# Moving parked tensors in pieces, and ending all split-block units inside the five-slot rotation

### What does this kernel compute?

```python
def conv_ffn(h, w_in, conv_w, conv_b, w_out):
    s = h.shape[1]
    u = h @ w_in                                    # 2048 -> 2 * 5632
    up = jnp.pad(u, ((0, 0), (CONV_WIDTH - 1, 0), (0, 0)))
    c = conv_b
    for j in range(CONV_WIDTH):
        c = c + conv_w[j] * up[:, j:j + s]
    g, val = c[..., :D_FF], c[..., D_FF:]
    return (jax.nn.gelu(g, approximate=True) * val) @ w_out   # 5632 -> 2048

for layer in range(DEPTH):
    ...                                             # mix = attention of this layer
    x = x + rms_norm(mix, post_gain)
    f = conv_ffn(rms_norm(x, ffn_norm_pre[layer]), ffn_w_in[layer], ffn_conv_w[layer],
                 ffn_conv_b[layer], ffn_w_out[layer])
    x = x + rms_norm(f, ffn_norm_post[layer])
```

### What was edited?

Each move of x becomes four moves of 512 columns. On the way out they are issued behind the used steps 1, 3, 5 and 7 of the up projection, the keys and the values of the first FFN behind 9 and 11; ScalarE awaits them just before it writes the first sums into their place, and no longer ahead of all later splits. On the way back each quarter is issued when the two units of the second half that read the sums in its place are used up. Keys and values come back behind 16 and 24 steps of SKV and no longer right behind x. In the second half of the down projection eight plain steps instead of four follow the first tile's last, so its last unit ends at entry 109 of 120 instead of 113, which is within the 100 entries of the five-slot rotation.

```diff
--- before.py
+++ after.py
@@ -64,7 +64,7 @@
 
 
 LEADS = (CUT, 5)
-REST, TAIL = 3, 4
+REST, TAILS = 3, (4, 8)
 
 
 def out_order():
@@ -85,7 +85,7 @@
     ks = range(PAIRS, FSTEPS)
     for half in range(2):
         first, second = ([(2 * half + j, k) for k in ks] for j in range(2))
-        between = first[LEADS[half]:-REST] + second[:-TAIL]
+        between = first[LEADS[half]:-REST] + second[:-TAILS[half]]
         for step in first[:LEADS[half]]:
             plain(*step)
         unit_starts.append(len(entries))
@@ -98,7 +98,7 @@
         for step in first[-REST:]:
             plain(*step)
         ends.append(len(entries))
-        for step in second[-TAIL:]:
+        for step in second[-TAILS[half]:]:
             plain(*step)
         ends.append(len(entries))
     return entries, raws, ends, unit_starts, unit_ends
@@ -130,6 +130,7 @@
 
 OUT_SLOTS, OUT_USERS = out_slots()
 UNITS = 2 * PAIRS
+PAIR_ENDS = [e + 1 for e in range(OUT_ENDS[1], OSTEPS) if OUT_ENTRIES[e][0] == "even"]
 
 
 MEMA, MEMA_T = 0, 0
@@ -280,7 +281,7 @@
         s4_lo = at("s4_lo", [P, PAIRS // 2, 256], F32R, KVB0 + 4 * KB)
         km_kept = nc.dram_tensor("km_kept", (P, MH * M), F32, kind="Internal").ap()
         vm_kept = nc.dram_tensor("vm_kept", (P, MH * M), F32, kind="Internal").ap()
-        x_kept = nc.dram_tensor("x_kept", (P, TT * D), F32, kind="Internal").ap()
+        x_kept = nc.dram_tensor("x_kept", (P, TT, D), F32, kind="Internal").ap()
 
         y_f = at("y_f", [P, TT, D], F32, XT0)
         fold_kept, fold_now = y_f[:, :, 1536:2048], y_f[:, :, 1024:1536]
@@ -686,32 +687,43 @@
                 pool.wait_ge(step_used, step)
                 pool.dma_start(dst[:, :], vec[name].partition_broadcast(P)).then_inc(gain_landed, 16)
 
-            def x_leaves(pieces):
-
-                pool.wait_ge(x_piece, pieces)
-                pool.dma_start(x_kept, x[:, :, :].rearrange("p t n -> p (t n)")).then_inc(x_spilled, 16)
+            def x_leaves(pieces, s_in):
+
+
+                for q in range(4):
+                    pool.wait_ge(x_piece, pieces)
+                    pool.wait_ge(step_used, s_in + 1 + 2 * q)
+                    pool.dma_start(x_kept[:, :, 512 * q:512 * (q + 1)],
+                                   x[:, :, 512 * q:512 * (q + 1)]).then_inc(x_spilled, 16)
 
             def x_returns(s_out):
 
-                pool.wait_ge(step_used, s_out + UNIT_ENDS[1])
-                pool.dma_start(x[:, :, :].rearrange("p t n -> p (t n)"), x_kept).then_inc(x_back, 16)
-
-            x_leaves(PIECES_IN0 + len(FFN_PIECES))
+
+                for q in range(4):
+                    pool.wait_ge(step_used, s_out + PAIR_ENDS[2 * q + 1])
+                    pool.dma_start(x[:, :, 512 * q:512 * (q + 1)],
+                                   x_kept[:, :, 512 * q:512 * (q + 1)]).then_inc(x_back, 16)
+
+            x_leaves(PIECES_IN0 + len(FFN_PIECES), IN0)
             pool.wait_ge(kv_summed, 1)
+            pool.wait_ge(step_used, IN0 + 9)
             pool.dma_start(km_kept, kmT_b[:, :, :].rearrange("p h m -> p (h m)"))\
                 .then_inc(kv_spilled, 16)
+            pool.wait_ge(step_used, IN0 + 11)
             pool.dma_start(vm_kept, vm_b[:, :, :, :].rearrange("p u h n -> p (u h n)"))\
                 .then_inc(kv_spilled, 16)
             gain_rows_of("ffn_post0", gain_f, OUT0)
             x_returns(OUT0)
+            pool.wait_ge(step_used, SKV)
+            causal_rows(2)
+            pool.wait_ge(step_used, SKV + 2 * DSTEPS)
             pool.dma_start(kmT_b[:, :, :].rearrange("p h m -> p (h m)"), km_kept)\
                 .then_inc(kv_back, 16)
+            pool.wait_ge(step_used, SKV + 3 * DSTEPS)
             pool.dma_start(vm_b[:, :, :, :].rearrange("p u h n -> p (u h n)"), vm_kept)\
                 .then_inc(kv_back, 16)
-            pool.wait_ge(step_used, SKV)
-            causal_rows(2)
             gain_rows_of("b_post", gain_ob, OB)
-            x_leaves(PIECES_IN1 + len(LAST_PIECES))
+            x_leaves(PIECES_IN1 + len(LAST_PIECES), IN1)
             gain_rows_of("ffn_post1", gain_f, OUT1)
             x_returns(OUT1)
 
@@ -2264,14 +2276,14 @@
 
                 def sums_hi(i):
 
+                    act.wait_ge(kv_spilled, 32)
+                    act.wait_ge(x_spilled, 64 * (layer + 1))
                     act.wait_ge(s_sums, val(layer * (PAIRS // 2) + 1, 1, i))
                     forms = scratch[:, 0].rearrange("p a b -> p (a b)")
                     at_i = lambda b: b[:, bass.ds(i, 1), :].rearrange("p a n -> p (a n)")
                     nc.scalar.activation(at_i(s32_hi), forms[:, 0:512], ACT.Copy)
                     nc.scalar.activation(at_i(s4_hi), forms[:, 512:768], ACT.Copy).then_inc(s_hi, 1)
 
-                act.wait_ge(kv_spilled, 32)
-                act.wait_ge(x_spilled, 16 * (layer + 1))
                 for first, end in ((0, PAIRS // 2), (PAIRS // 2, FJ)):
                     with act.Fori(first, end) as i:
                         for j in range(2):
@@ -2925,7 +2937,7 @@
                         second()
                 splits_to(s0 + ends[3])
                 if folds is not None:
-                    dve.wait_ge(x_back, 16 * (folds // 4 + 1))
+                    dve.wait_ge(x_back, 64 * (folds // 4 + 1))
 
                 def last_tile(t):
                     return nc.vector.tensor_tensor(y[:, t, 1536:2048],
```

### What does the profiler show before the change?

How to read it: one execution, slowest core, us unless ns; L and a number is a source line. 1 busy time by engine, 2 the same in 40 slices (tenths; PEclk the granted TensorE clock), 3 DMA queues, 4 the chain that set the end, 5 groups by cost and what they waited for, 6 DMA issues and landing times.

```text
span 2185.8 us, 32593 instructions
## 1 busy us (share of the span) xinstructions
PE 2157.1 (99%) x11589; PEld 1866.7 (85%) x11589; DVE 1624.2 (74%) x2280; ACT 1249.0 (57%) x1764; POOL 11.0 (1%) x28
## 2 busy tenths in 40 slices
PE   9999999999999999999899999999999999999997
PEld 8989988888888888888788889888888888888885
DVE  5757756677777767988779867567778776779786
ACT  5745745566555555655465567566565555555553
POOL 0000000000000000000000000000000000000000
PEclk9999999999999999999999999999999999999998
DMA  8555265565556565666656653655655555566664
GB/s 292 175 185 183 79 218 200 170 199 188 187 182 201 175 205 196 206 209 197 234 159 204 196 164 126 193 195 190 202 182 186 189 191 187 183 209 208 204 202 173
DMA packets 202664, 416.68 MB, mean 191 GB/s; under 512 B 13053, under 2 KB 13431, under 8 KB 201295
## 3 DMA queue, kind: packets, MB, share of 16 engines
q1 hardware_dynamic: 200687, 400.29, 56.6%
q0 software_dynamic: 1888, 15.21, 1.8%
HBM read 408.11 MB, written 7.34 MB: 190 GB/s over the span
## 4 chain that ended last, share of the span: by engine, by line
PE 96%; DVE 2%; DMA 1%; ACT 1%; issue 0%; DVEq 0%; POOL 0%; SPq 0%; ACTq 0%
PE ps L814 29%; PE ps L768 20%; PE ps L1308 20%; PE ps L822 15%; PE ps L852 4%; PE ps L862 3%; DMA w_raw<-in_ffn_w_out 1%; PE ps L1551 1%; PE ps L943 1%; PE ps L1454 0%; PE ps L1073 0%; DVE w_lo L2416 0%; PE ps L915 0%; PE ps L1008 0%; PE ps L1079 0%; PE ps L1104 0%
## 5 line engine op out<-in xcount | busy, mean ns | idle before, releaser
L2492 DVE TENSOR_TENSOR w_lo<-w_raw,w_hi 128x1024 fp32r<-128x1024 f32 x450 | 541.4, 1221 | 263.2 <-ACT w_hi L1771 259.1
L814 PE MATMUL ps<-xT,w_hi 128*128 128x512 f32 x2752 | 659.3, 391 | 0.0
L1771 ACT ACTIVATE w_hi<-w_raw 128x1024 fp32r<-128x1024 f32 (+1 forms) x466 | 476.9, 1040 | 230.8 <-PE ps L822 86.7
L814 PEld LDWEIGHTS ps<-xT,w_hi 128*128 128x128 f32 x2752 | 506.7, 189 | 98.7 <-issue 0.4
L822 PEld LDWEIGHTS ps<-xT,w_lo 128*128 128x128 f32 x2752 | 353.9, 192 | 18.6 <-DVE w_lo L2492 5.2
L822 PE MATMUL ps<-xT,w_lo 128*128 128x256 f32 x2752 | 359.0, 283 | 4.8 <-DVE w_lo L2492 4.8
L1308 PE MATMUL ps<-w_hi,hT_hi 128*128 128x512 f32 x576 | 227.4, 395 | 13.0 <-DVE w_lo L2416 11.8
L1308 PE MATMUL ps<-w_lo,hT_hi 128*128 128x512 f32 x576 | 226.5, 393 | 0.0
L1308 PE MATMUL ps<-w_hi,hT_lo 128*128 128x512 f32 x576 | 226.2, 393 | 0.0
L768 PE MATMUL ps<-w_hi,xT 128*128 128x512 f32 x640 | 203.2, 392 | 0.0
L2416 DVE TENSOR_TENSOR w_lo<-w_raw,w_hi 128x1024 fp32r<-128x1024 f32 x126 | 152.5, 1223 | 23.4 <-ACT w_hi L1725 16.3
(11 more groups left out here) (343 smaller groups left out, 2735.4 us busy)
## 6 DMA issues: line engine op xcount, KB each, us to landing
w_raw<-in_ffn_w_in SPq DMA_DIRECT2D x352, 512.0 KB, 4.1
w_raw<-in_ffn_w_out SPq DMA_DIRECT2D x176, 512.0 KB, 4.7
w_raw<-in_shared_w_kv SPq DMA_DIRECT2D x48, 512.0 KB, 4.4
w_raw<-in_a_w_o SPq DMA_DIRECT2D x32, 512.0 KB, 4.7
w_raw<-in_b_w_in SPq DMA_DIRECT2D x32, 512.0 KB, 4.6
w_raw<-in_b_w_o SPq DMA_DIRECT2D x32, 512.0 KB, 4.5
w_raw<-in_a_w_mem_kv SPq DMA_DIRECT2D x16, 512.0 KB, 6.0
w_raw<-in_b_w_mem_kv SPq DMA_DIRECT2D x16, 512.0 KB, 4.1
```

Source lines behind the costliest of these rows:

```text
L814: mm = nc.tensor.matmul(ps[:, base + m4, :].rearrange("p (a n) -> p a n", a=2), w_hi[:, slot, cols], xT[:, :, 2 * k + c, :], start=k == c ...
L1771: nc.scalar.activation(w_hi[:, s % R, 0:width], w_raw[:, s % R, 0:width], ACT.Copy)\
L2492: nc.vector.tensor_tensor(w_lo[:, s % R, :], w_raw[:, s % R, :], w_hi[:, s % R, :].bitcast(F32), ALU.subtract)\
```

### How long did it take before?

| what | value |
|---|---|
| median of 3 runs | 2188.17 us (2184.94 to 2188.7) |
| the profiled execution | 2188.01 us, span 2185.8 us |
| TensorE (PE) busy | 2157.1 us, 99% |
| weight loads of TensorE (PEld) busy | 1866.7 us, 85% |
| VectorE (DVE) busy | 1624.2 us, 74% |
| ScalarE (ACT) busy | 1249.0 us, 57% |
| HBM traffic | 408.11 MB read, 7.34 MB written, 190 GB/s |
| mean granted TensorE clock | 0.994 |

### What did the forecast say?

TensorE, busy for 99% of the span, was taken to set the end. Gains of 4.8 + 6.2 + 5.6 + 1.2 + 8.7 = 26.5 us, less 1.5 us kept for small delays, gave 2163 us, within 2157 to 2173.

### Faster or slower?

Run time went down by 1.1%.

| | before | after |
|---|---|---|
| median | 2187.01 us (2184.94 to 2188.7, 4 runs) | 2161.75 us (2161.0 to 2163.5, 4 runs) |
| span of the profiled execution | 2185.8 us | 2159.7 us |
| TensorE busy | 2157.1 us | 2147.9 us |
| mean granted TensorE clock | 0.994 | 0.999 |

The four runs of before are the three known so far and one of 2185.85 us. The ratio of the times is 0.9886, 95% interval 0.9869 to 0.9903, a gain of 1.1% that is clear of the noise. The span fell by 26.1 us: TensorE's time without work fell from 28.7 us (2185.8 - 2157.1) to 11.8 us (2159.7 - 2147.9), which is 16.9 us, and its busy time by 9.2 us for the same 11589 matmuls. Most of that is the clock: busy time times the missing share of the clock, added up over windows of 5 us, makes 8.3 us before and nothing after.

The account below looks back on a forecast made before the run.

Parts of the forecast that it names:

- 17.8 us of stalls: TensorE idle time to come back: 4.8 us at 385, 6.2 at 1080, 5.6 near 2155, 1.2 at units.
- 8.7 us of slow clock: Slower TensorE clock behind stalls: 2.6 us at 385, 3.6 at 1080, 2.5 in the last window, nearly all returning.
- 1.5 us for small delays: Allowance of 1.5 us kept back from the gain for small delays that the pieces bring.
- The wait at the start of the first FFN: At 385 us ScalarE's splits await landed keys and values; putting that wait later wins back 4.8 us of stall.
- The burst of x: Down projections: x returning at once starves weight loads; pieces win 6.2 us at 1080 and 5.6 near 2155.
- Units inside the five-slot rotation: Down projections: units that end in the rotation of the fifth slot save 1.2 us, lost in two waits.
- the same steps run, four plain ones behind the units instead of between them: Second halves of the down projections: moving four plain steps behind the units adds nothing to TensorE.
- Closer units: Among units, fewer plain steps: eight pieces each delay a load 4 us, 32 us of stalls, about 2194 us; held unlikely.

### Why the total was right and its parts were not

The prediction forecast 2163 us; 2161.75 us were measured. It read the loss as 17.8 us of stalls and 8.7 us of slow clock behind them, and kept 1.5 us for small delays; the traces gave back 16.9 us of idle and 9.2 us of busy time. That part held, because it was read from TensorE's own waits, which go whatever cause is removed. That the causes were weighed wrongly did not show in the total, since the change made all the edits at once; in that respect the total was luck. With x in pieces and the weight steps in their old order the kernel took 2173.57 us, where the prediction's terms would have given little more than 2164 us.

**The main cause.** Three things gave the time back, and the largest is one that the prediction priced at 1.2 us. A weight split is VectorE's share of making the high and low parts of one 512 KB step of weights; an epilogue is its work on a finished output tile (final sum, squares, gain). In the old order VectorE does the epilogue of the third output tile between two weight splits, so these come 5.1 us apart, and they are splits of the last four steps, which TensorE takes in two passes, one for each half of the tokens, and wants 1.4 us apart. TensorE ran dry at the end of each down projection. The change puts four more full plain steps (2.7 us of TensorE work each) behind the last unit (a group of four entries that share sums of weights), so the epilogue now falls beside full steps. Undoing the order alone made the kernel 11.8 us slower (2173.57 us; about 10 us when each kernel is set against the kernel before timed beside it) with waits of 3.2 and 3.5 us on these splits, though x came back in pieces. Keeping the old order but splitting all four steps ahead of the epilogue took 2162.42 us, with these waits gone. That isolates the epilogue between the splits. In the kernel before the two causes followed each other: at the end of the first down projection TensorE waited 3.98 us for a split whose weights were late, and 2.17 us for the next one, behind the epilogue.

**The wait at the start of the first FFN: right.** ScalarE held back all splits until keys and values had landed in DRAM. Moving the wait alone made the kernel before 7.0 us faster (7.4 us expected) while the moves stayed whole; TensorE's busy time between 385 and 405 us went from 15.22 to 19.99 us at full clock. The spreading of the moves out had no part in that stall.

**The burst of x: right as a mechanism, too large as a term.** The prediction laid 11.8 us of idle time and the clock behind it on the 2 MB that come back at once. In the kernel before, 12.03 us of the chain of waits are one weight load beside it, and the slowest load there took 12.7 us from issue to landing, against a median of 4.7. With the new order kept and x returned whole the time was 2167.78 us, 6.0 us above the kernel after, with 5.6 us of waits, of which 4.1 us were for the split behind the epilogue. The burst alone can therefore not have made the whole loss that was put down to it; the rest came with the old order. By the Trainium skill, page "DMA: Bandwidth & Descriptors", section "Queues, rings and completion order", each DMA engine takes its queue rows in turn, packet by packet. The trace agrees so far as it goes: x goes by the software queue and the weights by the hardware queue, and the weights landed late beside x (12.7 us) although the queues are different ones, while the 16 DMA engines were busy for all of 1080 to 1090 us (share 1.00, 380 GB/s).

**Units inside the five-slot rotation: 1.2 us were about right, but that was not what the order does.** The rotation is the stretch of 100 entries in which a fifth buffer takes part. A unit outside it makes TensorE wait 0.6 us in each of the places tried (by the starts of the matmuls around the one wait read, the loss is 0.89 us): moving the rotation onto the last unit moved these waits to the first and left the time at 2173.78 us; leaving eight units outside gave 4.9 us in eight waits and 2168.6 us, with one wait of 0.7 us behind the last units. The step that failed is the prediction's sentence that the same steps run, four plain ones behind the units instead of between them: their place was priced at nothing, and it decided what the epilogue met, which was worth 10 us or more. The chain of waits of before had shown it, with the epilogue between two splits right behind the late weight load; the prediction named the load and stopped there.

**Closer units: the danger hardly came.** The prediction feared that VectorE would be pressed by having four plain steps fewer between the units, and that each of the eight returning pieces would then delay a weight load by 4 us. VectorE's share among the units rose from 50.90 to 54.04 us of 60, and TensorE was busy for all 60. Beside the last quarter of x in the first down projection one weight load did take 9.12 us of the chain, and with the epilogue behind it that cost TensorE 0.5 us; no other returning piece led to a wait.

**The sum of the parts.** Step by step from the kernel before: 7.0 us for the await (2188.77 to 2181.77 us), 8.2 us for the pieces with the order still old (to 2173.57 us; this step also has the later return of keys and values and the moves out in pieces), 11.8 us for the order (to 2161.75 us). They make 27.0 us and not the measured 25.3 us, because the kernel before was 1.8 us slower beside these experiments. The other way round, the order is worth 14.0 us while x still moves back whole (2181.77 to 2167.78 us, again with the later return and the pieces out), and the pieces then 6.0 us. By medians, then, the pieces are worth 6 to 8 us and the order 12 to 14 us; with each kernel set against the kernel before timed beside it, the lower ends are about 4 and 10 us. The order is the larger part either way. Not tried: the later return of keys and values by itself, the order alone on the kernel before, and x returned whole with all four splits ahead of the epilogue.

### What carries over to other kernels?

When a late load stands in a chain of waits, read on to the next wait of the engine that matters: here the second one came from an epilogue between two hand-overs, and it outlived the repair of the load. Where the consumer takes its last steps in passes, each hand-over is wanted in a fraction of the usual time, so long work of the producer belongs ahead of full steps or behind the last hand-over. Await a transfer at the first use of what it guards, not at the start of the stage.

### What did the runs show of the hardware beyond that?

In these traces the longer stalls cost clock as well as idle time, and the shorter ones did not. Behind the wait of 3.98 us in the kernel before, the matmuls start 0.43 us apart (1087.75, 1088.18) instead of 0.227, which is the 1.2 GHz level instead of 2.4 GHz, and the granted clock of that stretch was 0.74: 13.85 us of busy time there lost 3.6 us by it. With the old order and x in pieces, the wait of 3.21 us ended at 1080.90 us, and the clock fell just behind it (windows of 1 us, columns as above):

```profile
1080.00:1081.00 1.00, 0.10 (x1) 0.10 (x1) 0.85 (x1) 0.00 (x0) 0.00 (x0) 1.00 0.01 4
1081.00:1082.00 1.00, 1.00 (x4) 0.81 (x5) 0.00 (x0) 0.00 (x0) 0.00 (x0) 0.90 0.00 0
1082.00:1083.00 1.00, 1.00 (x4) 0.76 (x3) 0.00 (x0) 0.00 (x0) 0.00 (x0) 0.50 0.74 145
```

Behind a wait of 2.1 us, with x returned whole in the new order, the row still shows 1.00. The Trainium skill, page "TensorE: Matmul & The Clock Gate", section "Part 1: The HAM clock gate", has two levels of the clock only, half and full, with the half one after idleness; the two spacings agree with that. So cutting a stall of 6.1 us in two parts to one of 2.1 us was worth more than the 4.0 us of idle time.

Short waits are dearer than their rows for another reason. Behind a wait of 0.61 us the trace has 1.34 us from start to start over two matmuls that otherwise take 0.45 us, a loss of 0.89 us at full clock. Part of it is counted as busy time, so with eight such waits busy time was 2150.0 us instead of 2147.9 us at a mean granted clock of 1.000.
